# First layer of a two-layer trunk: the first head pair's q and k are projected from x times the norm's vector, and the norm's root is applied to the products

### What is the reference?

```python
def rms_norm(x, g):
    y = x * rsqrt(mean(x * x, axis=-1) + 1e-6)
    return y * g
for layer in range(2):
    h = rms_norm(x, norm_mix_g[layer])              # x (B, 2048, 1024)
    q, k, v, u, gates = split(h @ w_in[layer])      # q, k, v: 8 heads of 64; u: 512 channels
    y_a = moba_attention(q, k, v) @ w_branch_a[layer]   # top 3 of the past 256-key blocks + own block
    y_b = multiscale_pool(u, ...) @ w_branch_b[layer]
    g = sigmoid(gates)
    x = x + (g[0] * y_a + g[1] * y_b) @ w_out[layer]
    x = x + conv_gated_mlp(rms_norm(x, norm_ffn_g[layer]), ...)
y = rms_norm(x, norm_final_g)
```

### What does the change do?

In the first layer q and k of pair 0 are projected from x times the norm's vector, without the root. VectorE makes that input for chunk 0, GpSimd for chunks 1 to 3, into `hs`; GpSimd also takes a quarter of the squares. The root is copied from PSUM to SBUF (`tA`, `tB`); VectorE multiplies the q and k products by it in PSUM, ScalarE then copies both halves of each out. For v and everything later VectorE overwrites `hs` with the fully scaled rows; those of chunk 3 are written between the first attention steps. The second pair's keys of chunks 0 to 2 and the first pair's v of chunk 3 become fill of pair 0's attention, and two units of u move from pair 0 to pairs 1 and 2. The first two weight tiles are asked for before x, x lies in DRAM so that each transfer is one contiguous piece, and the vector of constants comes in two parts.

```diff
-    cnt = [(0, 2, 2), (0, 0, 1), (0, 0, 1), (3, 3, 4)] if l == 0 else [(0, 0, 2), (0, 0, 2), (0, 0, 2), (3, 3, 4)]
+    cnt = [(0, 0, 2), (0, 0, 2), (0, 0, 2), (3, 3, 4)] if l == 0 else [(0, 0, 2), (0, 0, 2), (0, 0, 2), (3, 3, 4)]
...
-            ks = [("k", nxt, c) for c in range(3 if (l, nxt) == (0, 1) else 0, NCH)]
+            ks = [("k", nxt, c) for c in range(NCH)]
             w0.append(("v", nxt, 2))
-            w1 = [("v", nxt, 3)] + ks[:3] + us[1]
-            w2 = ks[3:] + [("q", nxt, 2), ("q", nxt, 0), ("gA", nxt, 2), ("q", nxt, 1)] + us[2]
+            cut = 2 if (l, m) == (0, 0) else 3
+            w1 = [("v", 0, 3)] * ((l, m) == (0, 0)) + [("v", nxt, 3)] + ks[:cut] + us[1]
+            w2 = ks[cut:] + [("q", nxt, 2), ("q", nxt, 0), ("gA", nxt, 2), ("q", nxt, 1)] + us[2]
         segs.append((w0, w1, w2))
...
-        seen = [("q", 0), ("k", 0), ("v", 0)] + [("k", 1)] * (l == 0)
+        seen = [("q", 0), ("k", 0), ("v", 0)]
...
-    empty = {6: 0, 7: 0}
+    empty = {6: 1, 7: 5} if l == 0 else {6: 0, 7: 0}
...
-    x_d = din("xt", [NCH, 128, 8, 512])
+    x_d = din("xt", [NCH, 4, 128, 2, 512])
...
+            refill(2)
             g.dma_start(out=cb[:, :], in_=cb_d).then_inc(cb_in, lands(cb_in, "cb"))
             pool.wait_ge("x", 0, 3)
-            refill(4)
-            pool.wait_ge("x", 3, 3)
-            refill(RING - 4)
+            refill(1)
             g.dma_start(out=kz[64:72, :, :, :], in_=oh_d).then_inc(oh_in, lands(oh_in, "oh", 0))
+            pool.wait_ge("pv first")
+            for c in range(1, NCH):
+                for j in range(4):
+                    pool.wait_ge("x", c, j)
+                    for kc in (2 * j, 2 * j + 1):
+                        g.tensor_scalar(hs[:, c, kc, :], xs[:, c, kc, :], pv[:, GCOL[0] + kc:GCOL[0] + kc + 1], None,
+                                        ALU.mult).then_inc(pool.sem, pool.mark("xg", c, kc))
+                    if j == 0:
+                        if c >= 2:
+                            pool.wait_ge("stat", 0, c - 2)
+                        g.tensor_tensor(sq[:, c % 2, 0:2, :], xs[:, c, 0:2, :], xs[:, c, 0:2, :], ALU.mult).then_inc(
+                            pool.sem, pool.mark("sq", 0, c, 0))
+                if c == 2:
+                    refill(2)
+            refill(RING - 5)
...
-            s.dma_start(out=pv[:, :], in_=pvec_d).then_inc(pv_in, lands(pv_in, "pv"))
+            s.dma_start(out=pv[:, 0:PV_CW0], in_=pvec_d[:, 0:PV_CW0]).then_inc(pv0_in, lands(pv0_in, "pv first"))
             for c in range(NCH):
                 for j in range(4):
-                    s.dma_start(out=xs[:, c, 2 * j:2 * j + 2, :], in_=x_d[c, :, 2 * j:2 * j + 2, :]).then_inc(
+                    s.dma_start(out=xs[:, c, 2 * j:2 * j + 2, :], in_=x_d[c, j]).then_inc(
                         x_in[c][j], lands(x_in[c][j], "x", c, j))
+            s.dma_start(out=pv[:, PV_CW0:], in_=pvec_d[:, PV_CW0:]).then_inc(pv_in, lands(pv_in, "pv"))
...
+            def first_projections():
+
+                for c in range(NCH):
+                    bq = FIRST_BANKS["q", c]
+                    wq, wk = weights(0, "q", 0), weights(0, "k", 0)
+                    claim(bq, "q", 0, 0, c)
+                    claim(bq + 1, "k", 0, 0, c)
+                    for kc in range(8):
+                        pe.wait_ge("xg", c, kc)
+                        ins = t.matmul(bank(bq), wq[:, kc, :], hs[:, c, kc, :], start=(kc == 0), stop=(kc == 7))
+                        if kc == 7:
+                            ins.then_inc(pe.sem, pe.mark("Pq", 0, 0, c))
+                        ins = t.matmul(bank(bq + 1), wk[:, kc, :], hs[:, c, kc, :], start=(kc == 0), stop=(kc == 7))
+                        if kc == 7:
+                            ins.then_inc(pe.sem, pe.mark("Pk", 0, 0, c))
+                    if c == 3:
+                        used(0, "q", 0)
+                        used(0, "k", 0)
+                    stat(0, c)
+                    if c > 0:
+                        bv = FIRST_BANKS["v", c - 1]
+                        w = weights(0, "v", 0)
+                        claim(bv, "v", 0, 0, c - 1)
+                        project_v(w, 0, c - 1, bv, 0, 4).then_inc(pe.sem, pe.mark("Pv", 0, 0, c - 1))
+
             def mixer(l):
                 n = MIX[l]
                 use = 0
-                for c in range(NCH):
-                    if l == 0 and c < 3:
-                        stat(n, c + 1)
+                if l == 0:
+                    first_projections()
+                for c in range(NCH if l > 0 else 0):
                     for kind in ("q", "k", "v"):
                         b = use % 6
                         use += 1
@@ -610,15 +651,8 @@
                         ins.then_inc(pe.sem, pe.mark("P" + kind, l, 0, c))
                         if c == 3:
                             used(l, kind, 0)
-                    if l > 0 and c == 0:
+                    if c == 0:
                         stat(n, 3)
-                    if l == 0 and c == 2:
-                        w = weights(l, "k", 1)
-                        for c1 in range(3):
-                            claim(use % 6, "k", l, 1, c1, also=("k other", l, 1, c1))
-                            project(w, n, c1, use % 6).then_inc(pe.sem, pe.mark("Pk", l, 1, c1))
-                            use += 1
-                        use -= 3
...
+                if n == 0:
+                    if c >= 2:
+                        act.wait_ge("k scaled", c - 2)
+                    a.activation((tA, tB)[c % 2][:, :], bank(b), AF.Exp, scale=-0.5).then_inc(
+                        act.sem, act.mark("rstd copy", c))
...
-            def first_squares(c):
-                for j in range(4):
+            def first_squares(c, *pieces):
...
+            def first_evictions():
+
+                act.wait_ge("pv first")
+                a.activation(early[:, :], pv[:, PV_EPS:PV_EPS + 1], AF.Square)
+                first_squares(0, 0, 1, 2, 3)
+                for c in range(NCH):
+                    root(0, c)
+                    if c < 3:
+                        first_squares(c + 1, 1)
+                    b = FIRST_BANKS["q", c]
+                    act.wait_ge("q scaled", c)
+                    for h in range(2):
+                        a.activation(qz[0:64, h, chunk(c)], bank(b)[h * 64:(h + 1) * 64, :], AF.Copy).then_inc(
+                            act.sem, act.mark("q" if h else "q half", 0, 0, c))
+                    act.wait_ge("k scaled", c)
+                    for h in range(2):
+                        a.activation(kz[0:64, 0, h, chunk(c)], bank(b + 1)[h * 64:(h + 1) * 64, :], AF.Copy).then_inc(
+                            act.sem, act.mark("k other", 0, 0, c))
+                    if c < 3:
+                        first_squares(c + 1, 2)
+                    if c < 3:
+                        first_squares(c + 1, 3)
+
             def mixer(l):
                 n = MIX[l]
-                for c in range(NCH):
-                    if l == 0 and c < 3:
-                        first_squares(c + 1)
-                        root(0, c + 1)
...
-                    if l == 0 and c == 2:
-                        for c1 in range(3):
-                            act.wait_ge("Pk", l, 1, c1)
-                            for h in range(2):
-                                a.activation(kz[0:64, 1, h, chunk(c1)], bank(3 + c1)[h * 64:(h + 1) * 64, :],
-                                             AF.Copy).then_inc(act.sem, act.mark("k other", l, 1, c1))
...
+            def first_evictions():
+
+                dve.wait_ge("pv first")
+                for kc in range(8):
+                    dve.wait_ge("x", 0, kc // 2)
+                    v.tensor_scalar(hs[:, 0, kc, :], xs[:, 0, kc, :], pv[:, GCOL[0] + kc:GCOL[0] + kc + 1], None,
+                                    ALU.mult).then_inc(dve.sem, dve.mark("xg", 0, kc))
+                for c in range(NCH):
+                    b = FIRST_BANKS["q", c]
+                    dve.wait_ge("rstd copy", c)
+                    for i, kind in enumerate("qk"):
+                        dve.wait_ge("P" + kind, 0, 0, c)
+                        v.tensor_tensor(bank(b + i), bank(b + i), (tA, tB)[c % 2][:, :], ALU.mult).then_inc(
+                            dve.sem, dve.mark(kind + " scaled", c))
+                    if c < 3:
+                        scale_rows(0, c)
+                    k_out(0, 0, c, b + 1)
+                    if c > 0:
+                        v_out(0, 0, c - 1, FIRST_BANKS["v", c - 1])
+
             def mixer(l):
                 n = MIX[l]
                 for st in range(2):
                     v.memset(Vt[:, st, :, :, 64:65], 1.0).then_inc(dve.sem, dve.mark("v ones", l, st))
                 v.memset(qz[64:72, :, :].bitcast(F32), 0.0).then_inc(dve.sem, dve.mark("qz zero", l))
-                for c in range(NCH):
+                if l == 0:
+                    first_evictions()
+                for c in range(NCH if l > 0 else 0):
```

(44 more changed lines are left out.)

### Where does the old version spend its time?

One profiled execution on the slowest core, in us unless ns is written; L12 is line 12 of the kernel. 1 busy time (PEld: TensorE's weight loads), 2 busy tenths in 40 slices (PEclk: granted clock), 3 DMA queues, 4 the chain that ended last, 5 costly groups with the idle time before them and its releaser, 6 DMA issues.

```text
span 1838.2 us, 30347 instructions; the slowest of 8 cores (1836.3 to 1839.1 us)
## 1 busy us (share of the span) xinstructions
PE 1802.0 (98%) x11128; PEld 885.7 (48%) x11128; DVE 1130.9 (62%) x1627; ACT 842.5 (46%) x1008; POOL 448.5 (24%) x442
## 2 busy tenths in 40 slices
PE   5999999999999999999999999999999999999997
PEld 2666544444444444444466665444444444444443
DVE  5755743336777377567785657333477755765777
ACT  5688862224543044044448888322345412422444
POOL 1000000006433034034630000000354412421445
PEclk9999999999999999999999999999999999999999
DMA  8421212221422222322042221222222222222224
GB/s 218 65 33 27 44 30 35 35 35 18 70 35 41 40 35 31 50 37 35 11 71 32 35 32 31 35 35 35 35 47 38 44 41 32 41 38 41 33 31 183
DMA packets 59904, 84.39 MB, mean 46 GB/s; under 512 B 25568, under 2 KB 29792, under 8 KB 59744
## 3 DMA queue, kind: packets, MB, share of 16 engines
q0 software_dynamic: 33760, 60.40, 21.8%
q1 hardware_dynamic: 26000, 22.06, 4.2%
HBM read 129.44 MB, written 8.39 MB: 75 GB/s over the span
## 4 chain that ended last, share of the span: by engine, by line
PE 93%; DVE 2%; DMA 2%; issue 1%; SPq 1%; ACT 1%; POOL 0%; DVEq 0%; POOLq 0%; ACTq 0%
PE ps L587 52%; PE ps L771 15%; PE ps L642 6%; PE ps L756 6%; PE ps L661 4%; PE ps L727 3%; PE ps L734 3%; PE ps L594 3%; DMA xs<-xt 2%; SPq L509 1%; DVE hs L966 1%; DVE tv L1202 1%; DVE yst L966 0%; PE ps L706 0%; PE ps L577 0%
## 5 line engine op out<-in xcount | busy, mean ns | idle before, releaser
L587 PE MATMUL ps<-hs,ring 128*128 128x512 bf16 x4608 | 1049.6, 380 | 2.2 <-DVE gm L1104 1.6
L587 PEld LDWEIGHTS ps<-hs,ring 128*128 128x128 bf16 x4608 | 447.7, 98 | 535.3 <-issue 8.9
L873 ACT ACTIVATE Pt<-ps 128x1024 bf16<-128x1024 f32 (+1 forms) x320 | 279.3, 895 | 64.9 <-PE ps L642 57.6
L771 PE MATMUL ps<-hid,ring 128*128 128x512 bf16 x1408 | 305.9, 379 | 0.0
L1202 DVE SCALAR_TENSOR_TENSOR tg<-ps,pv,tg 128x1024 f32<-128x1024 f32 (+2 forms) x176 | 225.8, 1283 | 91.9 <-ACT tg L931 82.3
L443 POOL TENSOR_TENSOR hid<-tg,tv 128x1024 bf16<-128x1024 f32 x82 | 193.1, 2354 | 356.5 <-DVE tv L1202 347.8
L1202 DVE SCALAR_TENSOR_TENSOR tv<-ps,pv,tv 128x1024 f32<-128x1024 f32 (+2 forms) x176 | 225.8, 1283 | 69.8 <-ACT tv L931 60.2
L931 ACT ACTIVATE tg<-ps,pv 128x1024 f32<-128x1024 f32 x88 | 106.0, 1204 | 320.4 <-PE ps L587 320.4
L771 PEld LDWEIGHTS ps<-hid,ring 128*128 128x128 bf16 x1408 | 137.4, 98 | 166.5 <-issue 2.0
L931 ACT ACTIVATE tv<-ps,pv 128x1024 f32<-128x1024 f32 x88 | 106.0, 1205 | 183.9 <-PE ps L587 183.9
L642 PE MATMUL ps<-qz,kz 72*128 72x512 bf16 (+3 forms) x640 | 169.9, 346 | 0.4 <-ACT Pt L873 0.4
(11 more groups left out here) (84 smaller groups left out, 1255.6 us busy)
## 6 DMA issues: line engine op xcount, KB each, us to landing
ring<-w_up POOLq DMA_DIRECT2D x88, 256.0 KB, 4.1
ring<-w_in POOLq DMA_DIRECT2D x64, 256.0 KB, 4.9
xs<-xt SPq DMA_DIRECT2D x16, 512.0 KB, 18.1
yt<-yst SPq DMA_DIRECT2D x16, 512.0 KB, 2.7
ring<-w_down POOLq DMA_DIRECT2D x32, 224.0 KB, 4.1
ring<-w_ab POOLq DMA_DIRECT2D x16, 256.0 KB, 4.0
ring<-w_out POOLq DMA_DIRECT2D x16, 256.0 KB, 4.9
ring<-w_down POOLq DMA_DIRECT2D x16, 256.0 KB, 4.4
```

The costliest lines, as they stand in the source:

```text
L587: ins = t.matmul(bank(b), w[:, kc, :], hs[:, c, kc, :], start=(kc == 0), stop=(kc == 7))
L771: ins = t.matmul(bank(b), w[:, kc, :], hid[:, kc, chunk(c)], start=(kc == 0), stop=(kc == hi - lo - 1))
L873: a.activation(Pt[:, pi, 0:w], ps[:, sl * 1024:sl * 1024 + w], AF.Exp, scale=0.125).then_inc(act.sem, act.mark("E", l, s))
```

### What were the times without the change?

| What | before |
|---|---|
| median of 3 runs | 1839.96 us (1839.52 to 1840.24) |
| the profiled execution | 1840.38 us |
| its span on the profiled core | 1838.2 us |
| PE busy | 1802.0 us, 98% |
| DVE, ACT, POOL busy | 1130.9, 842.5, 448.5 us |
| chain of waits, PE's share | 93% |
| mean of one row scaling (L966, 128x512) | 743 ns, 128 of them |
| mean of one exponential (L873) | 895 ns, 320 of them |

### What happened to the run time?

New time over old: 1.0117, so slower.

The changed kernel took 1861.28 us (1860.91 to 1861.42, 4 runs) beside 1839.74 us (1839.23 to 1840.24) for the kernel before: the ratio is 1.0117, 95% interval 1.0099 to 1.0134. It is 21.5 us slower. All times are medians of the executions in which both dies kept the same clock; in some of the others one die, or both, ran lower and took longer, and they are left out.

A forecast was written before the change was run, and what follows sets the result against it. TensorE was taken as held up until 62 us by x and the chain of root, row scaling and projections, and as the bound later. 9.2 - 7.4 - 1 + 2 gave about 3 us gained: 1837 us, range 1831 to 1844.

The forecast's parts named there:

- the price of GpSimd's multiplication: Start, behind x's last piece: GpSimd's last multiplications by the norm's vector were put at 1.4 us.
- its way to the other side: Start: GpSimd's multiplication at two-input price, 1.16 us, ends 10 us behind x: 1846 us; slower by over 0.2%: 0.24.
- The gain at the start: Before attention: q and k products skip the wait for root and row scaling; first exponential at about 53 us, 9.2 gained.
- The work moved into attention: In attention, already filled by TensorE: second pair's keys, 5.4 us, and one chunk of v, 1.95, cost about 7.4 back.
- The crowded entry into attention: Start of attention: 5.4 us of chunk 3's row scaling put between VectorE's first steps, mostly hidden, costing 1 us.
- three steps of slack between mask and values: Start of attention: this slack was to hide most of the added row scaling, leaving 1 us.
- The 2 us set against it: Start: weights that already lie ready and denser arrival of x were to offset the crowded entry, gaining 2 us.

### Why was the prediction wrong?

1837 us were predicted, 3 us faster, and 1861.3 us were measured, 21.5 us slower, far outside the range of 1831 to 1844.

**The step that failed** is the price of GpSimd's multiplication of x by the norm's vector. The prediction took 1.4 us for the last two, 0.7 us each, with no row of this form on GpSimd behind it; that is near the 0.61 us that a cast of the same 128x512 takes there, and so let GpSimd keep up with x. The trace of the changed kernel has 1.556 us for each. Eight of them and the squares of a chunk are 14.3 us, three chunks with the weight issues 43.7 us in one row, from 18.85 to 62.57 us, while x's transfers ended at about 38 us. **This is the main cause of the outcome**: with a cast in place of the multiplication, which leaves the norm's vector out of q and k, and everything else unchanged, the kernel took 1840.5 us, 20.8 us less, and the first exponential came at 51.6 us in place of 72.0. With the multiplications on VectorE, nothing left out, it took 1849.9 us, 11.4 us less.

The prediction did name this as its way to the other side, but priced it at GpSimd's two-input operation, 1.16 us, as if that were the dearest that a simple operation could be: 11.6 us a chunk and 1846 us. An operation with one tensor and a scalar for each partition costs a third more than one with two tensors. The Trainium skill, "GPSIMD Engine Reference", section 4.1, says of elementwise work there that two-input operations are about twice as slow as VectorE and one-input ones are roughly at line rate. For a two-input operation the traces come near it (1157 ns on GpSimd, 688 on VectorE), and for a cast they agree (611 ns on GpSimd, about 690 on VectorE, where it read PSUM); for this multiplication they do not: 1556 ns on GpSimd against 484 on VectorE, and the measurement decides.

**The gain at the start**, at the assumed price, was right in size. The last q and k products no longer wait for the root, only their scaling does, and the prediction put the first exponential at 53 us against 62.2 before; its terms add up to 53.5. With the cast it came at 51.6: GpSimd's last cast ended at 42.9 us, where the terms had put the last multiplication's end at 45.4, and the chain behind it took 8.7 us in place of 8.1. With GpSimd's real price the gain is never reached.

**The work moved into attention**, put at 7.4 us, came to 6.2 between the first output of attention and the gates. TensorE idled 3.2 us in this stretch before and 1.2 after, so part of the work went into its waits. With the keys of three chunks projected before attention again, the time from the first exponential to the first sigmoid fell by 6.0 us, and the kernel's by 2.9, since the start and the part behind the first sigmoid got longer. That nearly all of it would come back was right.

**The crowded entry into attention** was put at 1 us, hidden by three steps of slack between mask and values. It took 5.3 us more than before from the first exponential to the first output, and 5.0 with the cast. That slack serves the mask only. VectorE also evicts the block gate, and TensorE's next instructions, parts of v in the same bank, wait for that: four row scalings stand ahead of it, and TensorE idles for 3.1 us. Then it runs on at the lower clock. Of the 5.3 us, 3.4 are TensorE's added idle time (4.05 us in place of 0.64) and 1.9 are matmuls that take longer, at a mean granted clock of 0.78 in place of 1.00. With all but 16 columns of these row scalings cut away the wait was gone and the kernel 2.4 us faster. What the two other waits, for the copies of q and for the exponential (1.2 and 1.7 us in the trace), cost by themselves was not isolated.

**The 2 us set against it**, for weights that lie ready and x that comes more densely, had no row behind it. With the cast, gain and losses are 10.6 - 5.0 - 6.2 = -0.6 us, and 1840.5 was measured beside 1839.8. So even with GpSimd's work near the assumed price there was no gain of 3 us: the entry was a second term with too small a size. The weights asked for ahead of x, the contiguous transfers of x, GpSimd's quarter of the squares and the moved units of u were not run alone, and what each of them is worth stays open.

### What carries over to other kernels?

Price an operation on GpSimd from a row with the same form: same operands, same scalar, same types. Where there is none, take well above the dearest row for the bad case, since a cast at 0.61 us and a multiplication by a per-partition vector at 1.56 us differ by 2.5 times at one size. Then multiply by all instances that stand in line, not by those behind the last transfer: here 43.7 us of work began at 19 us, and the data were all there at 38. And work moved from a stretch with waits into one that its engine fills comes back nearly in full (7.4 us estimated, 6.2 measured), so the start must win more than that before anything is gained.

### What did the runs show of the hardware?

A multiplication by a vector with one value for each partition was dearer on GpSimd than its cast or its two-input operations at 128x512: 1552 to 1589 ns in all 24, 1556 in the mean, beside 611 and 1157. Its squares of 128x1024 with both inputs the same tile took 1.89 us, less than the 2.36 us of its product of two different f32 tiles of that size.

TensorE's granted clock fell to 0.64, 0.70, 0.84, 0.61 and 0.73 of full speed in the five windows of 10 us from 30 to 80 us (the third column from the end in these rows: length; busy us and instructions of PE, PEld, DVE, ACT, POOL; granted clock, DMA share, GB/s); in the kernel before it stood at 1.00 there. Up to 62.7 us TensorE waited for GpSimd between pairs of matmuls, and after that for the chain into attention.

```profile
30.00:40.00 10.00, 8.82 (x51) 3.97 (x52) 2.47 (x5) 2.36 (x4) 10.00 (x7) 0.64 0.77 271
40.00:50.00 10.00, 6.35 (x18) 1.54 (x17) 6.82 (x11) 4.50 (x7) 9.98 (x9) 0.70 0.13 14
50.00:60.00 10.00, 6.58 (x48) 3.02 (x47) 7.01 (x11) 6.86 (x10) 10.00 (x7) 0.84 0.23 41
60.00:70.00 10.00, 8.60 (x48) 3.93 (x46) 1.99 (x4) 2.20 (x4) 5.79 (x8) 0.61 0.52 72
70.00:80.00 10.00, 4.32 (x40) 3.28 (x40) 7.80 (x17) 4.51 (x8) 0.00 (x0) 0.73 0.53 87
```

The level is 1.2 GHz in place of 2.4: the eight matmuls of the last sum of squares, which lie on the path to the first exponential, took 3.62 us in place of the 1.89 that eight take at full clock. In one execution of the kernel with the cast and without the row scalings two cores got the full clock back at different times (0.80 and 1.00 of it granted from 60 to 70 us), and their spans differ by 5.1 us. So waits at the start of attention cost more than their length, 3.4 us of idle time and 1.9 us of slower matmuls, and not the same on each core.
